# Values of two dilated attention groups applied after the mixing of raw rows, in a hybrid decoder layer on eight cores

## What was changed

The value projections of groups 1 and 2 are no longer made per tile. With A = P V and V = X W, the kernel computes P X first ("mix", plain fp32, feature-major result of 8 x 2 groups x 4 heads x 136 columns) and multiplies that by W ("apply", plain fp32, weights unsplit). Keys of both dilated groups are sorted by residue class, so that one tile of x rows meets 17 columns per head of 3 kinds (204 columns). Raw x is read feature-major from DRAM and split without norm or transpose; the norm weight goes into the split of the projection weights, the row's root into the key norm's epsilon and into the copied probabilities. All scores are made in one step after the last key. Weights are packed by the host in the order of use, 4 KB per partition and unit. Sums of squares come from further copies of the rows (x_rows), and the mix reads a third (x_classes, 4 MB). The ring has nine buffers, and high and low parts six each.

```diff
-    prep(add("lines"), "own", 0, P)
-    prep(add("start"), "own", 1, GLU_ROWS - P)
...
-    for g in range(NG):
-
-        tiles = group_tiles[g]
-        tokens("v", g, [tiles[1], tiles[0]] + tiles[2:], ("in", COL_V + g * CW))
...
+    add("lines")
+    keys(0, 7, opens=True)
+    keys(0, 6)
+    keys(0, "halo", closes=True)
+    keys(1, 7, opens=True)
+    keys(1, 6).jobs.append("own")
+    keys(1, 5)
+    keys(1, 4)
+    keys(1, 3)
+    keys(1, "halo", closes=True)
+    query(0)
+    keys(2, 5, opens=True)
+    query(1)
+    keys(2, 4)
+    query(2)
+    for tile in (3, 7, 6, 2, 1):
+        keys(2, tile)
+    keys(2, 0, closes=True)
+    features("glu", ("in", COL_GLU), KT, 0, rows=GLU_ROWS)
+    add("score")
+    features("val", ("in", COL_VAL), KT, 1, rows=GLU_ROWS)
+    values(0, 7, opens=True)
+    values(0, 6)
+    values(0, "halo", closes=True)
+    add("turn")
+    gate(B_ATT, 0, 0).jobs.append("sums")
+    add("mix")
+    gate(B_ATT, 1, 0)
+    for g in (1, 2):
+        add("apply", g=g, load=(("in", COL_V + g * CW), KT // UNIT_K))
+    query(CROSS)
...
+        def tile_hi(act, e):
+            wait_entry(act, e)
+            if e.what == "x" and e.key in X_BEFORE:
+                act.wait_ge(tok_done, next(st for st in OPEN if (st.kind, st.g, st.tile) == ("k", 2, X_BEFORE[e.key])).t + 1)
+            if e.what == "memx":
+                act.wait_ge(mixed, 2 * KT)
+            hi = tile_parts(e.what, e.key)[0][:].rearrange("p k c -> p (k c)")
+            nc.scalar.copy(hi, raw_tile(e)).then_inc(xt_hi, 1)
+        def tile_lo(dve, e):
+            dve.wait_ge(xt_hi, e.m + 1)
+            hi, lo = (part[:].rearrange("p k c -> p (k c)") for part in tile_parts(e.what, e.key))
+            nc.vector.tensor_tensor(lo, raw_tile(e), hi.bitcast(F32), ALU.subtract).then_inc(xt_lo, 1)
...
+        def split_lo(dve, e):
+            dve.wait_ge(w_hi, e.m + 1)
+            src, hi, lo = raw[:, e.n % RING], whi[:, e.m % SPLIT].bitcast(F32), wlo[:, e.m % SPLIT]
+            if e.norm is None:
+                nc.vector.tensor_tensor(lo, src, hi, ALU.subtract).then_inc(w_lo, 1)
+                return
+            for kk in range(UNIT_K):
+                c = e.norm + e.key[1] * UNIT_K + kk
+                part = nc.vector.scalar_tensor_tensor(lo[:, kk], src[:, kk], norm_w[:, c:c + 1], hi[:, kk], ALU.mult, ALU.subtract)
+            part.then_inc(w_lo, 1)
...
+        def k_dve_scale(dve, st):
+            n = tok_rows(st)
+            r = slice(0, n)
+            dve.wait_ge(k_rstd_done, st.i + 1)
+            if st.i:
+                dve.wait_ge(k_turned, st.i)
+            nc.vector.tensor_tensor(k_normed[r].rearrange("p (h d) -> p h d", h=NH),
+                                    psum[r, st.bank, :].rearrange("p (h d) -> p h d", h=NH),
+                                    k_rstd[r, st.i % 2].unsqueeze(2).to_broadcast([n, NH, HD]), ALU.mult).then_inc(k_scaled, 1)
...
+        def score_pe(pe):
+            pe.wait_ge(q_spread, NG)
+            wait_banks(pe, 2, 3)
+            pe.wait_ge(k_copied, K_LAST.i + 1)
+            for h in range(NH):
+                mm = nc.tensor.matmul(psum[:, 2 + h // 2, h % 2 * 2 * P:(h % 2 + 1) * 2 * P], q_p[:, 0, h], k0_t[:, h, HALO:HALO + 2 * P],
+                                      start=True, stop=True, skip_group_check=True)
+            mm.then_inc(scores_done, 1)
+            wait_banks(pe, 4, 5)
+            for h in range(NH):
+                for j in range(4):
+                    mm = nc.tensor.matmul(psum[32 * j:32 * j + 32, 4 + h // 2, h % 2 * 160:(h % 2 + 1) * 160],
+                                          q_p[:, 1, h, 32 * j:32 * j + 32], k1_t[:, h, 3 - j, 1:K1W],
+                                          start=True, stop=True, skip_group_check=True)
+            mm.then_inc(scores_done, 1)
+            wait_banks(pe, 6, 7)
+            for h in range(NH):
+                for j in range(4):
+                    mm = nc.tensor.matmul(psum[32 * j:32 * j + 32, 6 + h // 2, h % 2 * 2 * P:(h % 2 + 1) * 2 * P],
+                                          q_p[:, 2, h, 32 * j:32 * j + 32], k2_t[:, h, 3 - j],
+                                          start=True, stop=True, skip_group_check=True)
+            mm.then_inc(scores_done, 1)
+            wait_banks(pe, 0, 1)
+            for h in range(NH):
+                nc.tensor.matmul(psum[32 * h:32 * h + 32, 0, 0:H0_W], q_halo[:, 0, h], k0_t[:, h, 0:H0_W],
+                                 start=True, stop=True, skip_group_check=True)
+            for q in range(HALO):
+                for h in range(NH):
+                    nc.tensor.matmul(psum[32 * h:32 * h + 32, 0, H0_W:H0_W + K1W], q_halo[:, 1 + q, h], k1_t[:, h, 3 - q],
+                                     start=False, stop=q == 1, skip_group_check=True)
+                for h in range(NH):
+                    mm = nc.tensor.matmul(psum[32 * h:32 * h + 32, 1, 0:H1_W], q_halo[:, 3 + q, h], k2_t[:, h, 3 - q],
+                                          start=q == 0, stop=q == 1, skip_group_check=True)
+            mm.then_inc(scores_done, 1)
+            for n, banks in enumerate(((2, 3), (4, 5), (6, 7), (0, 1))):
+                frees(banks, (scores_added, n + 1))
...
-        def v_pe_sums(pe, st):
...
-            for h in range(NH):
-                mm = nc.tensor.matmul(block(st.sums, h, first, end - first), v_t[r, b, h * HD:(h + 1) * HD],
-                                      p_t[r, b, h, first:end], start=st.first_of_all and h % 2 == 0,
-                                      stop=st.last_of_all, skip_group_check=True)
...
+        def p1_copy(f, k):
+            n, j = 2 * k + f, 3 - k
+            at_ = SEG if f == 0 else 0
+            src = bank_heads(2 + f)[:, :, 32 * j:32 * j + 32].rearrange("p h (f q) -> p h f q", f=2)
+            dst = p_t[:, n, :, at_:at_ + 2 * SEG].rearrange("p h (f q) -> p h f q", q=SEG)[:, :, :, 0:16]
+            return src, dst, rstd_class[:, n:n + 1]
...
+        def load_classes(act):
+            act.wait_ge(scores_done, 4)
+            for n in range(TILES):
+                act.dma_start(x_class[:, n], x_classes[n]).then_inc(class_rows, 16)
+        def mix_pe(pe):
+            pe.wait_ge(p_act, P_ACT_3)
+            pe.wait_ge(p_dve, P_DVE_3)
+            pe.wait_ge(class_rows, 16 * TILES)
+            for k in range(KT):
+                for j in range(4):
+                    bank, half = 4 + j, j // 2
+                    if k == 0:
+                        wait_banks(pe, bank)
+                    elif j % 2 == 0:
+                        pe.wait_ge((mix_act_copied, mix_dve_copied)[half], k)
+                    heads = psum[:, bank, 0:NH * PXO].rearrange("p (h s) -> p h s", h=NH)
+                    for f in range(2):
+                        n = 2 * (3 - j) + f
+                        mm = nc.tensor.matmul(heads[:, :, f * SEG:f * SEG + PXW], x_class[:, n, k * P:(k + 1) * P],
+                                              p_t[:, n].rearrange("p h s -> p (h s)"), start=f == 0, stop=f == 1, skip_group_check=True)
+                    if j % 2:
+                        mm.then_inc(mixed, 1)
+            frees((4, 5), (mix_act_copied, KT))
+            frees((6, 7), (mix_dve_copied, KT))
+        def mix_src(half):
+            return psum[:, 4 + 2 * half:6 + 2 * half, 0:NH * PXO].rearrange("p j (h s) -> p j h s", h=NH)
+        def mix_dst(k, half, gi):
+            return mixed_x[:, k, gi].rearrange("p h (j s) -> p j h s", j=4)[:, 2 * half:2 * half + 2]
+        def mix_act(act, k):
+            act.wait_ge(mixed, 2 * k + 1)
+            weight = norm_w[:, N_ATT + k:N_ATT + k + 1]
+            nc.scalar.activation(mix_dst(k, 0, 0), mix_src(0)[:, :, :, SEG:3 * SEG], ACT.Copy, scale=weight)
+            for f in range(2):
+                cp = nc.scalar.activation(mix_dst(k, 0, 1)[:, :, :, f * SEG:(f + 1) * SEG],
+                                          mix_src(0)[:, :, :, f * 3 * SEG:f * 3 * SEG + SEG], ACT.Copy, scale=weight)
+            cp.then_inc(mix_act_copied, 1)
+        def apply_pe(pe, st):
+            gi = st.g - 1
+            for i, e in enumerate(st.units):
+                wait_entry(pe, e)
                 for kk in range(UNIT_K):
                     k = i * UNIT_K + kk
+                    if gi == 0:
+                        pe.wait_ge(mix_act_copied, k + 1)
+                        pe.wait_ge(mix_dve_copied, k + 1)
+                    for h in range(NH):
+                        mm = nc.tensor.matmul(sums_block(h), raw[:, e.n % RING, kk, h * HD:(h + 1) * HD], mixed_x[:, k, gi, h],
+                                              start=False, stop=st.g == 2 and k == KT - 1, skip_group_check=True)
+                mm.then_inc(native_used, 1)
...
+        "params": params, "identity": np.eye(P, dtype=np.float32), "w_units": np.stack([unit(u.key) for u in weights]),
...
+        grid = padded.reshape(TILES, 8, 4, 4, D).transpose(0, 3, 2, 1, 4).reshape(TILES, P, D)
```

(231 more changed lines are left out.)

2047 lines of the change are left out of this document (1110 added, 937 removed).

## The program it belongs to

```python
xn = rms_norm(x, attn_norm_w)                        # 1024 x 1024, f32
z = xn @ w_in
zq, zk, zv, zc_val, zc_gate, zx_q, zg = split(z)     # q, k, v: 3 groups x 4 heads x 128
q, k = rms_norm(q, q_norm_w), rms_norm(k, k_norm_w)  # per head
for g, (window, dil) in enumerate(((128, 1), (512, 4), (2048, 16))):
    # query t attends to keys t, t - dil, ..., t - window; bias by distance
    p_g = exp(q_g @ k_g.T * 128**-0.5 + bias - m_g);  o_g = p_g @ v_g / sum(p_g)
attn = sum over g of o_g weighted by its softmax denominator   # 512 channels
y_attn = attn @ w_attn_o
y_conv = silu(layer_norm(depthwise_conv31(zc_val * sigmoid(zc_gate)))) @ w_conv_o
y_cross = cross_attention(zx_q, rms_norm(mem) @ w_mem_kv) @ w_cross_o      # 256 memory rows
h = x + (sigmoid(g_att) * y_attn + sigmoid(g_conv) * y_conv + sigmoid(g_cross) * y_cross) @ w_out
up = depthwise_conv3(rms_norm(h) @ w_up)
out = h + (silu(gate half of up) * other half) @ w_down
```

## The kernel as it stood

| | |
|---|---|
| time, median of 3 executions | 585.13 us (583.71 to 586.3) |
| span of the profiled execution | 586.7 us |
| PE busy, matmul records | 551.5 us, 3576 |
| DVE, ACT, POOL busy | 269.2, 189.3, 32.6 us |
| HBM read | 99.12 MB |
| three-matmul lines L625, L626, L627 on window tiles | 103.8, 99.9, 100.2 us |
| granted clock, mean, of the core shown | 0.988 |

### Its profile

One profiled execution on the slowest core, in us unless ns is written; L12 is line 12 of the kernel. 1 busy time (PEld: TensorE's weight loads), 2 busy tenths in 40 slices (PEclk: granted clock), 3 DMA queues, 4 the chain that ended last, 5 costly groups with the idle time before them and its releaser, 6 DMA issues.

```text
span 586.7 us, 8850 instructions; the slowest of 8 cores (584.1 to 586.7 us)
## 1 busy us (share of the span) xinstructions
PE 551.5 (94%) x3576; PEld 476.8 (81%) x3576; DVE 269.2 (46%) x519; ACT 189.3 (32%) x314; POOL 32.6 (6%) x67
## 2 busy tenths in 40 slices
PE   6789899999999999999999987999999899989995
PEld 1776778688888998787788877999899899988873
DVE  1576574254333596534633307433421255445455
ACT  2463532131111473202200006319410153442452
POOL 1012112101111000000000001000000000000000
PEclk9989999999999999999999997999999999999998
DMA  8995821372116685400400188587589799999991
GB/s 194 323 280 84 256 66 31 78 227 44 37 36 165 169 255 166 144 1 0 145 1 0 35 251 253 181 249 201 161 260 275 221 281 279 295 287 281 308 275 39
DMA packets 68265, 100.27 MB, mean 171 GB/s; under 512 B 4185, under 2 KB 34873, under 8 KB 68187
## 3 DMA queue, kind: packets, MB, share of 16 engines
q1 hardware_dynamic: 60136, 95.71, 54.5%
q10 hardware_dynamic: 8088, 3.98, 4.0%
HBM read 99.12 MB, written 0.56 MB: 170 GB/s over the span
## 4 chain that ended last, share of the span: by engine, by line
issue 49%; PE 34%; DMA 5%; POOL 4%; SPq 3%; DVE 3%; ACT 1%; POOLq 0%; ACTq 0%
PE psum L693 22%; DMA raw<-w_down 3%; PE psum L625 3%; PE psum L627 3%; PE psum L626 3%; POOL k_rstd L919 3%; SPq L567 2%; DMA x_rows<-x_window 2%; PE psum L818 1%; DVE wlo L592 1%; POOL k_ms L915 1%; ACT whi L586 1%; PE psum L1176 1%; POOL row_rstd L801 0%; PE psum L868 0%
## 5 line engine op out<-in xcount | busy, mean ns | idle before, releaser
L625 PE MATMUL psum<-wlo,window_hi 128*128 128x512 f32 (+1 forms) x256 | 103.8, 405 | 0.0
L627 PE MATMUL psum<-whi,window_lo 128*128 128x512 f32 (+1 forms) x256 | 100.2, 391 | 0.0
L626 PE MATMUL psum<-whi,window_hi 128*128 128x512 f32 (+1 forms) x256 | 99.9, 390 | 0.0
L693 PE MATMUL psum<-own,raw 128*128 128x130 f32 (+1 forms) x768 | 96.6, 286 | 1.7 <-DVE lines_sb L979 1.7
L693 PEld LDWEIGHTS psum<-own,raw 128*128 128x128 f32 x768 | 93.3, 196 | 3.3 <-DVE lines_sb L979 1.9
L592 DVE TENSOR_TENSOR wlo<-raw,whi 128x1024 fp32r<-128x1024 f32 x54 | 64.5, 1220 | 62.7 <-ACT whi L586 62.4
L693 PEld LDWEIGHTS psum<-hn,raw 128*128 128x128 f32 x704 | 80.0, 191 | 1.6 <-issue 0.9
L693 PE MATMUL psum<-hn,raw 128*128 128x130 f32 x704 | 80.2, 275 | 0.7 <-DVE hn L1274 0.7
L586 ACT CAST whi<-raw 128x1024 fp32r<-128x1024 f32 x54 | 55.2, 1047 | 57.5 <-DMA raw<-w_down 42.7
L627 PEld LDWEIGHTS psum<-whi,window_lo 128*128 128x128 f32 (+1 forms) x256 | 46.4, 181 | 12.1 <-issue 0.5
L626 PEld LDWEIGHTS psum<-whi,window_hi 128*128 128x128 f32 (+1 forms) x256 | 46.7, 182 | 10.5 <-issue 1.1
(11 more groups left out here) (156 smaller groups left out, 650.2 us busy)
## 6 DMA issues: line engine op xcount, KB each, us to landing
raw<-w_in SPq DMA_DIRECT2D x72, 512.0 KB, 5.7
raw<-w_up SPq DMA_DIRECT2D x88, 256.0 KB, 7.1
raw<-w_down SPq DMA_DIRECT2D x22, 512.0 KB, 9.1
x_rows<-x_window SPq DMA_DIRECT2D x8, 512.0 KB, 11.3
raw<-w_mem_kv SPq DMA_DIRECT2D x8, 512.0 KB, 5.8
raw<-w_out SPq DMA_DIRECT2D x8, 512.0 KB, 6.0
bias<-bias_lines ACTq DMA_DIRECT2D x15, 256.0 KB
raw<-w_attn_o SPq DMA_DIRECT2D x4, 512.0 KB, 9.0
```

The lines of the kernel that those rows point to most:

```text
L625: nc.tensor.matmul(dst, lhs[0], rhs[1], start=first, stop=False, skip_group_check=True)
L626: nc.tensor.matmul(dst, lhs[0], rhs[0], start=False, stop=False, skip_group_check=True)
L627: return nc.tensor.matmul(dst, lhs[1], rhs[0], start=False, stop=last, skip_group_check=True)
L693: mm = nc.tensor.matmul(block(st.pair, f, 0, st.rows, st.rows), raw[:, n % RING, kk, f * P:(f + 1) * P], rhs[:, k, 0:st.rows], start=k == ...
```

## Timing with the edit

The kernel now needs 9.9% less time.

| | before | after |
|---|---|---|
| time, median of 3 executions | 585.13 us | 527.79 us (527.09 to 547.91) |
| ratio after to before, 95% interval | | 0.9007 (0.8965 to 0.9048) |
| span of the profiled execution | 586.7 us | 525.7 us |
| HBM read | 99.12 MB | 105.56 MB |
| DMA packets | 68265 | 33648 |

The account below looks back on a forecast made before the run. TensorE was taken to bound the kernel: 585 - 95 - 13 - 6 - 6 + 38 = 503 us. With stalls of 3, 5 and 1 us and 4 us back for packed weights, 508 us was predicted, range 492 to 526.

Parts of the forecast that it names:

- The value steps taken out: Value projections of groups 1 and 2: 13 whole V steps at 7.15 us and a short one, about 97 us off TensorE.
- The mix and the application at +38 us: Added fp32 matmuls on TensorE: 64 of 204 columns, 23 us, and 64 of 136 columns, 15.3 us.
- Scores at -6 us: Bulk score matmuls on TensorE stream 11,536 columns instead of 14,848, saving 6 us.
- Stalls of 8 us at the mix: New waits: PSUM banks and small copies, perhaps 3 us; softmax, probability copies and 4 MB of raw rows, perhaps 5.
- the start ..., 1 us more: Kernel start: 2 MB of weights and a tile still load before the first projection, costing 1 us more.
- extra 10 MB: Risk in the feature steps: the added input, at 288 GB/s, starves them, +35 us.
- the chain of the key norms: Risk in the 17 K steps: square, sum, root and scale pace them at 7.15 us instead of 6, +20 us.
- a wait of 6.2 us and some transposes: The wait for normed memory rows, 6.2 us, vanishes with the 96 input transposes, which were put at 13 us in all.
- Packed weights at -4 us: Feed-forward stage: host-packed weights may shorten its waits, where the DMA share is 0.99 in one stretch; 4 us booked.
- the strongest way to end not faster: K steps paced by their norm chain (+20 us), mix at half speed behind copies (+23), feature steps starved (+35): about 586 us.

## Afterwards

### Why the prediction was right in direction and 20 us short

The main cause of the result: 13 value projections of whole tiles and one short one, 7.15 us a tile on TensorE, were replaced by a mix of raw rows and one projection, 22.2 and 14.8 us. The stage that holds them went from 151.7 to 96.5 us, in which TensorE never stops in either kernel. The main cause of the miss: the change also put 52 small bias loads as one block ahead of tiles and weights on SyncE's queue, and four mask additions on GpSimd among the key norms. With the loads spread between the others and the additions four key steps later, the kernel took 503.9 us, 24 us less (0.8555 of the kernel before instead of 0.9007); by the rows of the traces some 15 of the 24 us are the block's and some 9 the additions'.

- **The value steps taken out were priced at 97 us** (93 and a short step), by the distance between two of them. Taking them out of the kernel before, with nothing put in, made it 501.1 us: 84 us. TensorE's busy time fell by 93.9 us (551.5 to 457.6), so the price on TensorE was near; the steps also covered the load and norming of the memory rows, whose wait grew from 6.2 to 10.3 us, and the convolution, for whose sums TensorE then waited 4.5 us.
- **The mix and the application at +38 us**, from 1.76 ns per streamed column: 22.2 and 14.8 us measured, 37.0. The price held. But with seven eighths of them left out, only 22.7 of 32 us went on one core, since the weights behind them were then waited for 10.6 us instead of 3.8.
- **Scores at -6 us**: 11,536 columns at 1.76 ns would be 20.3 us; the step took 6.4. The term was mis-sized by 14 us, because the price per column was taken from matmuls with 128 output rows. The 16 with 32 rows, written to four different quarters of the PSUM partitions, took 1.9 us, as long as four with 128 rows. With the order of loops changed so that four in a row share a quarter, they took 4.6. The Trainium skill states in "TensorE: Matmul & The Clock Gate", section "Why this matters for your kernels", that small outputs placed at different multiples of 32 partitions run concurrently. The trace agrees, with a factor of four for the two dilated groups.
- **Stalls of 8 us at the mix** (its PSUM banks, softmax, copies, 4 MB of rows): none. TensorE is busy 96.50 of 96.50 us there, and the mix takes 22.2 us, less than the 23 of bare matmuls.
- **The step that failed is "the start ..., 1 us more"**: 2 MB of weights and a tile before the first projection were the only loss that was placed ahead of the mix. 80 transposes and the score matmuls left that stage, and its TensorE time fell from 172.6 to 145.3 us; yet it ends at 187.6 us, as before (187.5). The larger part is the block of bias loads: 15 of them of 256 KB had gone out on ScalarE's queue, one per key tile; the new layout has 48 of 32 KB and four more, on the queue of the ring. Each of the 48 holds the queue 0.70 us; the whole block holds it 35 us, in which the DMA moves some 48 GB/s, and TensorE waits 16.2 us for keys behind it. The smaller part is GpSimd: three of the four mask additions, 1.8 us each, delayed a key norm, and TensorE waited 2.7, 1.7 and 1.8 us behind them. The prediction counted bytes ("extra 10 MB"; HBM reads grew by 6.4) and the chain of the key norm as the risks, and neither the issues nor the additions. With the loads spread and the additions later, the stage was 24 us shorter on the slowest core (163.3 to 163.6 us) and the wait for scaled keys 7.1 us instead of 27.9. The start itself was dearer than 1 us too: TensorE's first wait is 9.6 us instead of 4.9, and no run took that away.
- **The clock was left out.** Behind the wait of 16.2 us TensorE ran matmuls 0.43 us apart instead of 0.23 for 3.1 us, at a granted clock of 0.50, and behind the wait of 2.7 us it had that clock for 6.8 us. The same 706 matmul records of the stage were busy 145.3 us there and 138.7 to 141.4 with the loads spread. At the first tile matmuls stand 0.43 us apart for 4.0 us as well, but the granted clock is given as 1.00 there, so the rows leave that open.
- **The stage from memory query to up projection** was to lose a wait of 6.2 us and some transposes; it grew by 1.9. The convolution runs on VectorE, and its last taps stood behind the splits of the cross values, so TensorE waited 6.6 us for them where it had not before. With the taps one step earlier the kernel took 498.1 instead of 503.9 us. A wait for weights, 5.0 us, remains; it was not taken away in any run.
- **Packed weights at -4 us in the feed-forward stage**: 7.8 us. The packets halved, and the rate in the page's last full slices is 323 to 342 GB/s. That packing alone does it was not tested: the ring also grew from eight to nine buffers, and the loads of the up projection from 256 to 512 KB. The stage's matmul records are the same 836.

With the loads spread, the time is 4 us from the forecast of 508, but by chance. The scores (14 us), the stalls that did not come (8) and the feed-forward stage (4) make it better by 26 us; the waits for the convolution (6.6), for weights (5.0) and at the start (4.7 more) and for the first key tile (up to 4.5) make it worse by about 21. This sum is an estimate from the waits of single cores.

What the prediction named as the strongest way to end not faster did not come as a whole: key steps stand 5.9 us apart where tiles are there and not 7.15, and the mix does not wait for its copies.

### What to carry to other kernels

Count DMA issues as well as bytes, queue by queue: here 52 small loads held their queue for 35 us, and the tiles behind them started that much later, while the DMA moved some 48 GB/s. Put the loads that are needed late between those that are needed soon, and do the same with side work on an engine that has a part in a chain, as the mask additions on GpSimd. When long steps are taken off the bounding engine, list what they covered (loads, convolution on another engine) and move that too; and price matmuls with few output rows by where their outputs lie, not by columns alone.

### What the runs showed of the hardware

- A load of 32 KB from DRAM (32 rows of 1 KB) took 0.70 us of SyncE's queue when many came in a row (33.62 us for 48), and a load of 512 KB between them 0.33 to 0.55 us. The Trainium skill, "DMA: Bandwidth & Descriptors", section "Issuing engines are not separate DMA queues", calls the sequencer's time to initiate a DMA "usually small relative to the DMA itself". Here it was not: 1.5 MB took 35 us of queue, and the measurement decides.
- fp32 matmuls with 32 output rows and 128 contraction rows ran four at a time in four quarters of the output partitions: 16 of 256 columns in 1.9 us, 16 of 160 in 1.3 us; in an order that repeats a quarter four times, 4.6 and 3.0 us.
- Two operations on VectorE (128 x 512, fp32 in, fp32r out) took 3.88 us where a 128 x 768 addition of 1.80 us ran on GpSimd, and 1.42 us at the same place of the kernel in which that addition came later.
